# Sample attention of mixer A in a hybrid decoder step: four sequences at a time instead of one

## The edit

The stage works on two units of four sequences. The four have 32 rows each of the 128 PSUM partitions, so that each matmul with 32 columns of weights stands in a quarter of the array's columns of its own. Cached keys and values come in a stream of 28 pieces, of two tiles for each of the four sequences (one tile in the last piece of seven), through three buffers of 1 MB; the second unit's keys alternate with the first unit's values. The masks are put into PSUM by TensorE (a matmul of a selection matrix with the mask in bf16), the scores are added to them there, ScalarE exponentiates straight from PSUM, and the division by the sum is made on the output instead of the probabilities. The top-k rounds are dealt out anew: 11 and 2 before the stage as they were, 17 in it (5, 8 and 4), 2 after it, and none in the merge; the mask of chosen keys is made before the merge.

```diff
-TOPK_ROUNDS = (11, 2, 1, (2, 3), 3)
-assert (TOPK_ROUNDS[0] + TOPK_ROUNDS[1] + NB * TOPK_ROUNDS[2] + sum(TOPK_ROUNDS[3]) + 2 * TOPK_ROUNDS[4]
-        == TOPK_SAMPLE // 8)
-A_CHUNKS = ((0, 1, 0), (1, 4, 1), (5, 4, 2), (9, 4, 2))
+TOPK_ROUNDS = (11, 2, (5, 8, 4), 2)
+assert TOPK_ROUNDS[0] + TOPK_ROUNDS[1] + sum(TOPK_ROUNDS[2]) + TOPK_ROUNDS[3] == TOPK_SAMPLE // 8
+A_UNITS = ((1, 2, 1), (3, 2, 1), (5, 2, 2), (7, 2, 2), (9, 2, 2), (11, 2, 2), (0, 1, 0))
+NU = len(A_UNITS)
+A_STREAM = ([("k", 0, i) for i in range(NU)] + [(kind, u, i) for i in range(NU) for kind, u in (("k", 1), ("v", 0))]
+            + [("v", 1, i) for i in range(NU)])
+A_BUFS = 3
...
+        abuf = [area[:, 2 * KEYS + 2048 * i:2 * KEYS + 2048 * (i + 1)] for i in range(A_BUFS)]
+        kTA = [stage[:, 2048 * i:2048 * (i + 1)] for i in range(2)]
...
+                def load_a(v):
+                    kind, u, i = A_STREAM[v]
+                    t0, nt, g = A_UNITS[i]
+                    s = 0 if kind == "k" else 1
+                    if v == 0:
+                        sp.wait_ge(ip_ready.sem, ip_ready.at(l, 16))
+                        alone(sp)
+                    if v >= A_BUFS:
+                        was, wu, wi_ = A_STREAM[v - A_BUFS]
+                        if was == "k":
+                            sp.wait_ge(at_turned.sem, at_turned.at(l, turns_at("k", wu, wi_) + 4))
+                        else:
+                            sp.wait_ge(av_done.sem, av_done.at(l, NU * wu + wi_ + 1))
+                        alone(sp)
+                    dst = abuf[v % A_BUFS][:, 0:4 * nt * 256].rearrange("p (b n c) -> p b n c", b=4, n=nt)
+                    for b4 in range(4):
+                        b = 4 * u + b4
+                        if g == 0:
+                            src = a["cache_a_kv0"][bass.ds(l, 1), bass.ds(b, 1), :, s].rearrange(
+                                "o b (n p) h d -> p (o b n) (h d)", p=P)
+                        elif g == 1:
+                            src = a["cache_a_kv1"][bass.ds(l, 1), bass.ds(b, 1), :, s].rearrange(
+                                "o b (n p) h d -> p (o b n) (h d)", p=P)[:, t0 - 1:t0 - 1 + nt, :]
+                        else:
+                            src = a["cache_a_kv2"][bass.ds(l, 1), bass.ds(b, 1), :, s].rearrange(
+                                "o b (i r) h d -> i (o b r) (h d)", r=16)[:, t0 - 5:t0 - 5 + nt, :]
+                        sp.dma_start(dst[:, b4], src).then_inc(a_in[v % A_BUFS].sem, 16)
+                for v in range(len(A_STREAM)):
+                    load_a(v)
...
-                pool.wait_ge(sj_out.sem, sj_out.at(l, NB))
+                pool.wait_ge(av_done.sem, av_done.at(l, 2 * NU))
...
+                def a_turn(u, i):
+                    t0, nt, g = A_UNITS[i]
+                    k = a_arrived("k", u, i)
+                    for s in range(4):
+                        to = a_bank(turns_at("k", u, i) + s)
                         for j in range(2):
+                            for n in range(nt):
+                                last = tr(bank(to, P, at=(j * nt + n) * P), k[:, s, n, j * P:(j + 1) * P], ident)
+                        last.then_inc(at_turned.sem, 1)
+                def a_query(s, g, j):
+                    at = ((s * 3 + g) * 2 + j) * 32
+                    return qA[:, at:at + 32]
+                def a_masks(u):
+                    if u == 0:
+                        pe.wait_ge(aq_ready.sem, aq_ready.at(l, 1))
+                    else:
+                        pe.wait_ge(a_exp.sem, a_exp.at(l, 1))
+                        pe.wait_ge(aq_ready.sem, aq_ready.at(l, 2))
+                    for b in range(4):
+                        n = min(512, A_COLS - b * 512)
+                        mm(bank(b, n), cbf("pick", 64)[:, u * P:(u + 1) * P], cbf("unseen", 64)[:, b * 512:b * 512 + n],
+                           start=True, stop=False)
+                def a_scores(u, i):
+                    t0, nt, g = A_UNITS[i]
+                    pe.wait_ge(at_taken.sem, at_taken.at(l, turns_at("k", u, i) + 4))
+                    kt = kTA[(NU * u + i) % 2]
+                    for j in range(2):
+                        for s in range(4):
+                            last = mm(ps[32 * s:32 * s + 32, 256 * i:256 * i + nt * P], a_query(s, g, j),
+                                      kt[:, s * 512 + j * nt * P:s * 512 + (j + 1) * nt * P], start=False,
+                                      stop=(i % 2 == 1 and j == 1))
+                    last.then_inc(a_scored.sem, 1)
+                def a_own_scores(u):
+                    for j in range(2):
+                        for g in range(3):
+                            for s in range(4):
+                                last = mm(ps[32 * s:32 * s + 32, A_OWN + g * NSAMP:A_OWN + (g + 1) * NSAMP], a_query(s, g, j),
+                                          kaT3[:, 2 * g + j, NPROMPT:T], start=False, stop=(j == 1 and g == 2))
+                    last.then_inc(a_ready.sem, 1)
+                def a_probs_turn(u):
+                    pe.wait_ge(a_exp.sem, a_exp.at(l, u + 1))
+                    for q in range(4):
+                        to = a_bank(turns_at("p", u) + q)
+                        for n in range(4 if q < 3 else 1):
+                            last = tr(bank(to, P, at=n * P), probs[:, q * 512 + n * P:q * 512 + (n + 1) * P], ident)
+                        if q == 3:
+                            for g in range(3):
+                                last = tr(bank(to, P, NSAMP, at=(g + 1) * P), probs[:, A_OWN + g * NSAMP:A_OWN + (g + 1) * NSAMP], ident)
+                        last.then_inc(at_turned.sem, 1)
+                def a_values(u, i):
+                    t0, nt, g = A_UNITS[i]
+                    v = a_arrived("v", u, i)
+                    pe.wait_ge(at_taken.sem, at_taken.at(l, turns_at("p", u) + i // 2 + 1))
+                    if i == 0 and u:
+                        pe.wait_ge(a_done.sem, a_done.at(l, u))
+                    for n in range(nt):
+                        for s in range(4):
+                            at = 256 * i + n * P + 32 * s
+                            last = mm(ps[32 * s:32 * s + 32, 7 * 512:7 * 512 + 256], probs[:, at:at + 32], v[:, s, n, :],
+                                      start=(i == 0 and n == 0), stop=False)
+                    last.then_inc(av_done.sem, 1)
+                def a_own_values(u):
+                    for g in range(3):
+                        for s in range(4):
+                            at = A_OWN + g * P + 32 * s
+                            last = mm(ps[32 * s:32 * s + 32, 7 * 512:7 * 512 + 256], probs[0:NSAMP, at:at + 32],
+                                      va3[0:NSAMP, 2, g * 256:(g + 1) * 256], start=False, stop=(g == 2))
+                    last.then_inc(a_out.sem, 1)
+                def a_rows_back(u):
+                    pe.wait_ge(a_rows.sem, a_rows.at(l, u + 1))
+                    for j in range(2):
+                        last = tr(bank(7, P, at=256 + j * P), arows[:, j * P:(j + 1) * P], ident)
+                    last.then_inc(a_back.sem, 1)
+                def sample_a():
+                    a_masks(0)
+                    for i in range(NU):
+                        a_turn(0, i)
+                        if i:
+                            a_scores(0, i - 1)
+                    a_scores(0, NU - 1)
+                    a_own_scores(0)
+                    a_turn(1, 0)
+                    a_probs_turn(0)
+                    a_masks(1)
+                    for i in range(NU):
+                        a_scores(1, i)
+                        if i + 1 < NU:
+                            a_turn(1, i + 1)
+                        else:
+                            a_own_scores(1)
+                        a_values(0, i)
+                    a_own_values(0)
+                    a_rows_back(0)
+                    a_probs_turn(1)
+                    for i in range(NU):
+                        a_values(1, i)
+                    a_own_values(1)
+                    a_rows_back(1)
...
+                def sample_a():
+                    def keys(u, i):
+                        c, nt = NU * u + i, A_UNITS[i][1]
+                        if c == 1:
+                            act.wait_ge(k_out.sem, k_out.at(l, k_out.per_layer))
+                        if c >= 2:
+                            act.wait_ge(a_scored.sem, a_scored.at(l, c - 1))
+                        for s in range(4):
+                            at = turns_at("k", u, i) + s
+                            act.wait_ge(at_turned.sem, at_turned.at(l, at + 1))
+                            copy(kTA[c % 2][:, s * 512:s * 512 + 2 * nt * P], bank(4 + at % 3, 2 * nt * P)).then_inc(at_taken.sem, 1)
+                    def exponent(u):
+                        act.wait_ge(a_max.sem, a_max.at(l, u + 1))
+                        if u:
+                            act.wait_ge(a_out.sem, a_out.at(l, u))
```

(230 more changed lines are left out.)

39 lines of the change are left out of this document (5 added, 34 removed).

## The computation

```python
A_GROUPS = ((128, 1), (512, 4), (2048, 16))   # (window, dilation), 4 heads of 64 each
...
def dilated_sample_group(q, k_new, v_new, k_buf, v_buf, dil, steps, win):
    db, t, hg, dh = q.shape
    lb = k_buf.shape[1]
    kc = jnp.concatenate([k_buf.astype(k_new.dtype), k_new], axis=1)
    vc = jnp.concatenate([v_buf.astype(v_new.dtype), v_new], axis=1)
    idx = lb + np.arange(t)[:, None] - np.arange(steps + 1)[None, :] * dil
    valid = jnp.asarray(idx >= 0)
    idx_c = np.maximum(idx, 0)
    ks, vs = kc[:, idx_c], vc[:, idx_c]
    s = jnp.einsum('bthd,btjhd->bthj', q, ks).astype(jnp.float32) * (dh ** -0.5)
    p, lse = masked_softmax(s, valid[None, :, None, :])
    o = jnp.einsum('bthj,btjhd->bthd', p.astype(vs.dtype), vs)
    ...
# the three groups' outputs are merged per head, by the weights of their softmax denominators
```

## The kernel as it stood

| | |
|---|---|
| time, median of 3 runs | 2589.12 us (2578.87 to 2597.32) |
| the profiled execution's own time | 2583.66 us |
| its span | 2582.1 us |
| busy over the span: TensorE, VectorE, ScalarE | 2311.3 us (90%), 945.6 us (37%), 470.3 us (18%) |
| moved by DMA | 382.04 MB, mean 148 GB/s |
| the chain that ended last | TensorE 78%, VectorE 8%, DMA 5%, ScalarE 3% |

### Profiler output for the unedited kernel

One profiled execution on the slowest core, in us unless ns is written; L12 is line 12 of the kernel. 1 busy time (PEld: TensorE's weight loads), 2 busy tenths in 40 slices (PEclk: granted clock), 3 DMA queues, 4 the chain that ended last, 5 costly groups with the idle time before them and its releaser, 6 DMA issues.

```text
span 2582.1 us, 30120 instructions
## 1 busy us (share of the span) xinstructions
PE 2311.3 (90%) x10376; PEld 1529.9 (59%) x10376; DVE 945.6 (37%) x1646; ACT 470.3 (18%) x984; POOL 278.6 (11%) x532
## 2 busy tenths in 40 slices
PE   5988899998888957899989999999888897599998
PEld 3766557765445625677667664776544474366766
DVE  2000346765557631200010023658556575212000
ACT  2100231113331112111011003211333211211100
POOL 3430000000002120000243000000000030200000
PEclk9999899988999968999999999999899998699999
DMA  5475316644454542243445732473744363422342
GB/s 173 138 240 166 119 67 249 214 176 156 155 162 131 164 147 74 77 137 124 133 133 195 245 96 89 171 273 102 262 132 159 106 211 100 131 98 98 118 126 69
DMA packets 317924, 382.04 MB, mean 148 GB/s; under 512 B 23901, under 2 KB 300966, under 8 KB 316138
## 3 DMA queue, kind: packets, MB, share of 16 engines
q1 hardware_dynamic: 292290, 257.40, 32.1%
q0 software_dynamic: 19712, 118.79, 13.0%
q10 hardware_dynamic: 5800, 4.30, 0.5%
HBM read 374.80 MB, written 92.91 MB: 181 GB/s over the span
## 4 chain that ended last, share of the span: by engine, by line
PE 78%; DVE 8%; DMA 5%; issue 4%; ACT 3%; POOLq 1%; SPq 1%; POOL 1%; DVEq 0%; ACTq 0%
PE ps L647 48%; PE ps L697 8%; PE ps L903 5%; PE ps L872 4%; PE ps L850 2%; DMA ring<-in_ffn_wd 2%; PE ps L803 1%; PE ps L739 1%; PE ps L749 1%; PE ps L834 1%; DVE area L1505 1%; DMA area<-in_cache_a_kv 1%; DVE best L1503 1%; PE ps L976 1%; POOLq L390 1%
## 5 line engine op out<-in xcount | busy, mean ns | idle before, releaser
L647 PE MATMUL ps<-h,ring 128*128 128x320 f32 x3200 | 871.8, 435 | 21.2 <-DVE h L1382 13.9
L647 PEld LDWEIGHTS ps<-h,ring 128*128 128x128 f32 x3200 | 611.7, 191 | 278.0 <-issue 14.1
L647 PE MATMUL ps<-area,ring 128*128 128x320 f32 x1280 | 348.5, 435 | 22.2 <-DMA ring<-in_ffn_wd 14.2
L697 PE MATMUL ps<-ring,h 128*128 128x256 f32 (+3 forms) x1440 | 315.5, 378 | 9.9 <-DVE h L1382 7.1
L647 PEld LDWEIGHTS ps<-area,ring 128*128 128x128 f32 x1280 | 243.8, 191 | 126.9 <-DMA ring<-in_ffn_wd 14.7
L697 PEld LDWEIGHTS ps<-ring,h 128*128 128x128 f32 (+1 forms) x1440 | 239.8, 175 | 80.0 <-issue 21.2
L1390 DVE TENSOR_TENSOR area<-silu,ps 128x320 f32 x64 | 31.2, 488 | 520.9 <-ACT silu L1113 520.9
L376 POOL DMA_DIRECT2D area<-in_cache_c_idx x256 | 137.0, 535 | 450.8 <-issue 435.7
L1503 DVE MAX8 best<-area 64x8 f32<-64x2112 f32 x64 | 150.3, 2349 | 4.4 <-DVE area L1505 3.2
L1505 DVE MATCH_REPLACE8 area<-best,area 64x2112 f32<-64x2112 f32 x64 | 149.4, 2334 | 0.3 <-issue 0.3
L1397 DVE SCALAR_TENSOR_TENSOR x<-ps,x 128x320 f32<-128x320 f32 x48 | 23.6, 492 | 330.7 <-PE ps L647 330.7
(11 more groups left out here) (195 smaller groups left out, 1892.9 us busy)
## 6 DMA issues: line engine op xcount, KB each, us to landing
out_s_a_kv<-in_cache_a_kv POOLq DMA_DIRECT2D x64, 1020.0 KB, 9.2
ring<-in_w_in SPq DMA_DIRECT2D x80, 512.0 KB, 4.8
ring<-in_ffn_wg SPq DMA_DIRECT2D x64, 512.0 KB, 4.6
ring<-in_ffn_wu SPq DMA_DIRECT2D x64, 512.0 KB, 7.2
ring<-in_ffn_wd SPq DMA_DIRECT2D x64, 512.0 KB, 5.4
area<-in_cache_a_kv SPq DMA_DIRECT2D x32, 1024.0 KB, 6.6
ring<-in_w_gate SPq DMA_DIRECT2D x48, 512.0 KB, 4.8
area<-in_cache_a_kv SPq DMA_DIRECT2D x32, 512.0 KB, 4.0
```

The costliest lines, as they stand in the source:

```text
L647: last = mm(bank(b, T), w[:, j, c0:c0 + P], rhs[:, j, :], start=(j == 0), stop=(j == k - 1))
L697: last = mm(dst, h3[:, k, t0:t0 + rows], w[:, k, :], start=(k == 0), stop=(k == KD - 1))
```

## On the chip

Faster: a run takes 4.1% less time than it did.

| | before | after |
|---|---|---|
| time, median of 4 runs | 2583.99 us (2578.45 to 2597.32) | 2482.32 us (2464.03 to 2498.74) |
| ratio, 95% interval | | 0.9588 (0.9536 to 0.9639) |
| the profiled execution's own time | 2583.66 us | 2492.45 us |
| changed stage, layer 0 | 624.4 to 805.9: 181.5 us | 648.9 to 772.6: 123.7 us |
| changed stage, layer 1 | 1886.8 to 2065.5: 178.7 us | 1854.0 to 1977.6: 123.6 us |

The kernel is faster by 4.1%; the medians differ by 102 us, 162 were forecast, and the time lies above the range. The ratio is estimated from the single runs, without those more than 1.5% above the fastest of their kernel, so it is not quite the quotient of the medians. The stage shrank by 113 us over both layers.

The account below looks back on a forecast made before the run. VectorE (about 92 us a layer) and DMA (75 to 90) overlap and replace TensorE as bounds; with bubble and last pieces the stage takes 102 us. Stage 79 plus mask 2.3 gives 2 times 81, 162 us saved: 2428 us, range 2404 to 2475.

Parts of the forecast that it names:

- TensorE bounds the stage, and four sequences side by side take it out of the way: Changed stage: TensorE's work falls from 156 us to some 76 us a layer and no longer bounds.
- The strongest way to a slower kernel: Changed stage: four sequences' matmuls run one after another, TensorE keeps 156 us, time near 2620 us; slower had chance 0.02.
- The forecast's price, 63 ns a record: Changed stage: at branch C's pace, 256 value records take about 16 us and 320 score records 20.
- VectorE is the new floor: Changed stage: 17 top-k rounds take about 81 us, other VectorE work adds 11, about 92 us together.
- The estimate of 11 us for VectorE's other work: Changed stage: maxima, queries and results on VectorE, added to about 81 us of top-k rounds.
- DMA overlaps with all this, so that the stage takes 102 us: Changed stage: 24 MB of loads take 75 to 90 us, overlapping VectorE's 92; saves about 79 us a layer.
- the bubble between the units: Changed stage: maximum, exponential and turn stand in a row between units; part of what lifts the stage to 102 us.
- The price of DMA, 270 GB/s: Stage loads: rate read from one sequence's 1.7 MB landing in 6.1 us alone, fixed latency included.
- the turns of the keys at the 32 us: Changed stage: TensorE's key transposes keep their 32 us; turning probabilities and masks adds about 8.
- The mask of chosen keys moves ahead of the merge: Ahead of branch C: making the mask before the merge removes 2.3 us there in each layer.
- VectorE's late start in the merge: Merge: VectorE starts late because the mask goes first; four PSUM banks should absorb it.

## Looking back

### Why the prediction was right in its direction and wrong in its size

**TensorE bounds the stage, and four sequences side by side take it out of the way: right, with luck in the price.** The stage (the sample attention of branch A, once in each layer) held 156 us of TensorE's work in 182 us. After the change it is 83 us, against 76 forecast. Sixteen value records of 256 columns pass in 1.04 us, 65 ns each; before, 32 of them took 7.10 us one after another, 222 ns each, both at a granted clock of 1.00. That is 3.4 times as fast with four sequences. From the trace before and the trace after:

```profile
655.31 7.10 PE ps L903 x32
```

```profile
689.25 1.04 PE ps L945 x16
```

The Trainium skill, "TensorE: Matmul & The Clock Gate", section "Why this matters for your kernels", says that matmuls of 32 columns of weights overlap when their outputs start at different multiples of 32 PSUM partitions, and gives 2.38 times for three; this trace agrees, with 3.4 for four. The strongest way to a slower kernel, that these matmuls would run one after another, did not come.

The forecast's price, 63 ns a record, was read from branch C, where 64 records of 512 columns pass in 4.01 us. It came within 2 ns of the 65 measured, but partly by luck, for that row is of another kind. Its weights are 32 by 32, it ran at a granted clock of 0.50, and its records last about 1054 ns at starts 63 ns apart, so that some 16 overlap; of the change's value records, 403 ns in the median, some 6 do. Its form, from the trace before:

```profile
L945 PE MATMUL ps<-area,uh 32*32 32x512 f32 x192 | 15.3, 1025 | 0.0
```

**VectorE is the new floor: right, but 6 us too low.** It was put at 92 us a layer. With the stage's loads left out the stage took 98.0 us in both layers. A top-k round was priced by its two long instructions, 2.35 and 2.33 us; round follows round every 5.15 us, because a short load and the waits between dependent instructions come on top, 0.47 us in each of 17, 8 us in all. The estimate of 11 us for VectorE's other work was about 2 us too high and hid part of this.

**DMA overlaps with all this, so that the stage takes 102 us: wrong, and the main cause of the miss.** The stage took 123.7 and 123.6 us, 22 more than forecast in each layer, 43 us of the time. The forecast looked at the volume alone (24 MB, 75 to 90 us) and took for granted that loads run ahead of their use. In the middle of the stage they could not. TensorE uses keys of the second unit one piece ahead of the values of the first, but the queue loads keys and values strictly in turns; with three buffers, each of five pieces of keys was issued only when the piece used just before it was done. The four issues and the landing of one such piece took 6.6 us, and TensorE had 0.8 us of other work in them: 25.4 us of waiting before the turns of keys (their transposes) in one layer. With nothing changed but the list of loads, put into the order of use, these waits fell to 2.2 us; the same middle part took 43 us instead of 64, with DMA at 271 GB/s instead of 162; the stage took 100.0 and 103.8 us, and the time was 2435.5 us, against 2483.6 for the unaltered change in the same series (ratios to the kernel before of 0.9365 and 0.9534). With all loads from the fourth piece on left out the kernel was no faster (0.9366), and its stage took 98.0 us. So the lack of a lead for the loads is what the change as made lost.

With the loads in the order of use the stage comes to the forecast's 102 us, but by two errors that cancel: 102 was 92 for VectorE and 10 for the bubble between the units and the last pieces, and the runs show 98 for VectorE and 2 to 6 above it. The price of DMA, 270 GB/s, was also read a little low: 1.7 MB in 6.13 us are 278.

**The clock made each wait dearer: not in the forecast.** It left the turns of the keys at the 32 us that they took before, at a mean granted clock of 0.94. In the stage after it was 0.76, and after a wait of 5.8 us the turn of a piece took 3.67 us at a granted clock of 0.50, the lower of the two levels, 1.2 GHz, against 1.99 in a turn of layer 1 at 1.00, 2.4 GHz. The Trainium skill, "TensorE: Matmul & The Clock Gate", section "HAM oscillation — how this bites in real kernels", describes this: a wait for data after a short burst of matmuls lets the clock fall, so that every next piece starts slow. This trace agrees, 3.67 against 1.99 us. Of the 21 us that the order of use takes off the middle part, 6 are TensorE's own busy time, 38.9 us at a clock of 0.73 and 32.9 at 0.84. The clock alone does not set the stage: with no loads it was 0.83 and the stage ended at VectorE's floor.

**The mask of chosen keys moves ahead of the merge and saves 2.3 us a layer: right where it acts, and lost beside it.** The 2.26 us between merge and branch C are gone, but the merge began at a lower clock (0.71 in its first 7.4 us, 1.00 before) and took 97.2 us instead of 95.0 in layer 0. From the merge's first matmul to the first step of branch C it is 98.7 us, before 98.9. VectorE's late start in the merge cost nothing that the trace shows: TensorE waits nowhere in it.

**What is left.** Of the 60 us between forecast and measured gain, the stage's 43 and the 4 or 5 of the mask are accounted for. The rest is smaller than the scatter of the executions: the prompt attention ahead of the stage ran at a granted clock of about 0.55 in one layer of each of the two traced executions of the change, and then took 24 us more. In the first of them the stages' gain of 113 us less these 24 makes all but 2 or 3 of the 91 us by which it is shorter than the traced execution before. The share of this fall in each median was not traced.

### What to carry to other kernels

A stream through a few buffers must be loaded in the order in which it is used; where two streams are woven together, write both orders down and count, for each piece, how much work lies between the release of its buffer and its use. None there means that nearly every landing is waited for in full, however low the mean DMA rate is (here 6.6 us with 0.8 us of work in them, at 162 GB/s). Whether a fourth buffer would have given the same lead was not tried. Price a chain of dependent instructions by the distance of their starts in the trace, not by the sum of their durations (5.15 against 4.68 us here), and take the price of a matmul from a row of its own shape and clock.

### What the runs showed of the hardware that was not expected

- With loads ahead of their use, transfers of 256 KB in rows of 1 KB kept up 338 to 355 GB/s over 15 us on end, where a single sequence's load on its own, its fixed part included, had shown 278 (1.7 MB in 6.13 us).
- One such transfer took the SyncE queue 0.37 to 0.47 us to issue, and the first three of a piece put the issue of the fourth off by 1.44 us.
- In some executions TensorE stayed at the lower clock level, 1.2 GHz, through the 50 us and more of the prompt attention although it was busy: in the first trace after the change it was busy for 71 of 74 us at a mean granted clock of 0.55, in layer 1 of the same execution for 51 of 57 us at 0.95. Of the change and its two variants, with the loads in the order of use and with most of them left out, three of four traces have such a stretch over most of one layer's prompt attention, and the trace of the kernel before has none. What brought it on is open.
